# FFN down projection by seven block products instead of eight, with partial outputs added in HBM

## The edit

Down is computed by the same seven-term form as up. The 64 hidden tiles are 32 k pairs and the 16 output tiles eight output pairs; an item is one k pair for one output pair (7 terms x 3 passes = 21 matmuls) and a weight unit holds two items. The items run in 39 rounds: round r works on output pair r mod 8 with up to eight k pairs in a sliding window (1 to 8 in the first rounds, 7 to 1 in the last), so each output pair is met in four or five rounds. The hidden terms of a k pair are formed once, by VectorE and ScalarE, and kept in one of eight slots. At the end of a round the seven terms are combined into one of two output tiles, which GpSimd's queue adds to `x_keep` in HBM with an accumulating DMA; the last two rounds add to a reloaded tile in SBUF instead. The output tiles are loaded back, squared and summed for the final norm. VectorE makes the low parts of the weights, GpSimd none in this stage. All 16 tiles of `X` are stored before the stage, not 10, and the weights are reordered on the host.

```diff
...
-FFN_CHUNKS, CHUNK_TILES = 8, 8
-UP_PAIRS, UP_UNITS, UP_TERMS, KEPT_X = 32, 128, 7, 10
+UP_PAIRS, UP_UNITS, UP_TERMS = 32, 128, 7
+DOWN_PAIRS, DOWN_OUTS, DOWN_UNITS = 32, 8, 128
...
-UNITS = U_FFN + FFN_CHUNKS * 32
+UNITS = U_FFN + UP_UNITS + DOWN_UNITS
...
+DOWN_ROUNDS = DOWN_PAIRS + DOWN_OUTS - 1
+ROUND_PAIRS = [range(max(0, r - DOWN_OUTS + 1), min(DOWN_PAIRS - 1, r) + 1) for r in range(DOWN_ROUNDS)]
+ITEMS = [(r, p) for r in range(DOWN_ROUNDS) for p in ROUND_PAIRS[r]]
+ROUND_OUT = [r % DOWN_OUTS for r in range(DOWN_ROUNDS)]
+ROUND_END = {r: ITEMS.index((r, ROUND_PAIRS[r][-1])) for r in range(DOWN_ROUNDS)}
+MID_ENDS = [r for r in range(DOWN_ROUNDS) if ROUND_END[r] % 2 == 0]
+STEADY = DOWN_OUTS - 1
+FORM_AT = {p: (-3, -2, -1, 1, 3, 6, 9, 12)[p] if p < 8 else 14 + 4 * (p - 8) + 1 for p in range(DOWN_PAIRS)}
+DIRECT = (DOWN_ROUNDS - 2, DOWN_ROUNDS - 1)
...
+
+def form_after(p):
+
+    if p < 8:
+        return U_SEVEN + 4 * SEVEN - 4 + p // 2 + 1
+    return U_DOWN + ITEMS.index((p - 1, p - 8)) // 2 + 1
...
-        HIN = place("hidden_in", [P, CHUNK_TILES, TOK], F32, TB + 14 * T)
-        HT = [[place(f"hidden_split{c}_{k}", [P, 2, TOK], F32R, TB + at * T) for k, at in enumerate(row)]
-              for c, row in enumerate(((22, 24, 26, 48, 50, 52, 54, 56), (0, 2, 4, 6, 8, 10, 12, 58)))]
+        HIN = [place(f"hidden_in{b}", [P, 4, HALF], F32, TB + (42 + 2 * b) * T) for b in range(2)]
+        SLOT_AT = ((14, 18), (21, 25), (48, 52), (55, 59), (62, 66), (28, 69), (0, 4), (7, 11))
+        HA = [place(f"hidden_sums{i}", [P, 4, 2, HALF], F32R, TB + at[0] * T) for i, at in enumerate(SLOT_AT)]
+        HAR = [place(f"hidden_sums_raw{i}", [P, 4, 2, HALF], F32, TB + at[0] * T) for i, at in enumerate(SLOT_AT)]
+        HB = [place(f"hidden_terms{i}", [P, 3, 2, HALF], F32R, TB + at[1] * T) for i, at in enumerate(SLOT_AT)]
...
+        CST = [place("down_out0", [P, 2, TOK], F32, TB + 46 * T),
+               place("down_out1", [P, 2, TOK], F32, ARENA + 32768 + 4 * C_COS)]
...
+        XO = [place(f"x_out{o}", [P, 2, TOK], F32, TB + at * T) for o, at in enumerate((16, 18, 21, 23, 25, 48, 50, 14))]
+        SQO = [place(f"out_squares{b}", [P, 2, TOK], F32, TB + (42 + 2 * b) * T) for b in range(2)]
+        ACO = place("out_square_sum", [P, 2, TOK], F32, TB + 52 * T)
...
+        def acc_stored(r):
+
+            return st_acc[r % 2], (PAGE_ROWS, 0)[r % 2] + 16 * (r // 2 + 1)
+
...
-            sp.wait_ge(t_out, G_MEMO + KEPT_X)
-            sp.dma_start(x_keep, X[:, 0:KEPT_X, :]).then_inc(st_x, 16)
+            sp.wait_ge(t_out, G_MEMO + KD)
+            sp.dma_start(x_keep, X[:, :, :]).then_inc(st_x, 16)
...
+            def load_up_unit(q):
+
+                sp.wait_ge(u_lo, 4 * SEVEN + q + 1)
+                sp.dma_start(UW[:, q % 4, :, :], w_stream[U_DOWN + q]).then_inc(ld_u[q % 4], 16)
+
+            def load_hidden(p):
+
+                if p >= 2:
+                    sp.wait_ge(h_lo, 2 * p - 2)
+                sp.wait_ge(st_h, 16 * (p + 2))
+                sp.dma_start(HIN[p % 2][:, :, :], h_keep[:, 2 * p:2 * p + 2, :].rearrange("p d (h n) -> p (d h) n", h=2))\
+                    .then_inc(ld_hin[p % 2], 16)
...
+            def load_x_out(o, r):
+
+                k = OUT_ORDER.index(o)
+                sp.wait_ge(*acc_stored(r))
+                if k >= 2:
+                    sp.wait_ge(*x_out_loaded(OUT_ORDER[k - 2]))
+                sp.dma_start(XO[o][:, :, :], x_keep[:, 2 * o:2 * o + 2, :]).then_inc(ld_xo[k % 2], 16)
...
-            for s in range(2):
-                sp.wait_ge(u_lo, 4 * SEVEN + 1 + s)
...
-            sp.wait_ge(st_h, 16 * (UP_PAIRS + 1))
-            with sp.Fori(0, FFN_CHUNKS - 1) as c:
-                sp.wait_ge(h_lo, c * CHUNK_TILES + CHUNK_TILES)
-                sp.dma_start(HIN[:, :, :], h_keep[:, bass.ds(c * CHUNK_TILES + CHUNK_TILES, CHUNK_TILES), :])\
-                    .then_inc(ld_h, 16)
-                with sp.Fori(0, 4) as i:
-                    for s in range(4):
-                        load_unit(c * 16 + i * 4 + (U_DOWN + 4 + s), s, c * 16 + i * 4 + (U_DOWN + 5 + s))
-            load_units(UNITS - 12, 12)
...
+            for q in range(4, DOWN_UNITS):
+                load_up_unit(q)
...
+                for p in range(4, DOWN_PAIRS):
+                    if q == FORM_AT[p - 2] + 5:
+                        load_hidden(p)
...
+            sp.wait_ge(w_used, U_DOWN + (ITEMS.index((33, 26)) // 2 + 1))
+            for o, r in ((5, DIRECT[0]), (6, DIRECT[1])):
+                load_x_out(o, r - DOWN_OUTS)
+            for o in (2, 3, 4):
+                load_x_out(o, DOWN_ROUNDS - DOWN_OUTS + 1 + o)
...
-            pool.wait_ge(u_sum_lo, 4 * SEVEN)
-            pool.sem_inc(w_lo, 4 * SEVEN)
-            with pool.Fori(U_DOWN // 4, UNITS // 4) as i:
...
+            pool.wait_ge(st_x, 16)
+            for r in range(DOWN_ROUNDS):
+                if r in DIRECT:
+                    continue
+                o = ROUND_OUT[r]
+                pool.wait_ge(u_ev, 7 * (SEVEN + r) + 14)
+                pool.dma_start(x_keep[:, 2 * o:2 * o + 2, :], CST[r % 2][:, :, :], accum_op=ALU.add)\
+                    .then_inc(st_acc[r % 2], 16)
...
+            def hidden_terms_hi(p):
...
+                nc.scalar.copy(HB[i][:, :, 0, :], HIN[p % 2][:, 1:4, :]).then_inc(h_hi, 1)
...
+            def hidden_sums_hi(p):
...
+                nc.scalar.copy(HA[i][:, :, 0, :], HAR[i][:, :, 1, :]).then_inc(h_hi, 1)
...
+            def form_hi(q):
+
+                for p in range(DOWN_PAIRS):
+                    if FORM_AT[p] + 1 == q:
+                        hidden_sums_hi(p)
+                    if FORM_AT[p] == q:
+                        hidden_terms_hi(p)
...
-            def down_hi(c, r):
-
-                act.wait_ge(ld_w[r % 4], (c * 4 + (U_SEVEN // 4 + r // 4 + 1)) * 16)
-                act.wait_ge(w_used, c * 16 + (U_DOWN + r - 1))
-                nc.scalar.copy(HL[r % 2][:, 0, :, :], RAW[:, r % 4, :, :]).then_inc(w_hi, 1)
...
+            def down_copies(r):
...
+                for n in range(4):
+                    up_copy(SEVEN + r, n)
...
+            def out_square(k, o):
...
+                dst = SQO[k % 2] if k else ACO
+                nc.scalar.activation(dst[:, :, :], XO[o][:, :, :], ACT.Square).then_inc(o_sq, 1)
+
+            for q in range(DOWN_UNITS):
...
+                    up_blocks_hi(0, n + 1)
+                for r in MID_ENDS:
+                    if ROUND_END[r] // 2 == q:
+                        down_copies(r)
+                if q < DOWN_UNITS - 1:
+                    up_sums_hi(0, n + 1)
...
+                form_hi(q)
+                for r in range(DOWN_ROUNDS):
+                    if ROUND_END[r] == 2 * q + 1:
+                        down_copies(r)
+                if q in OUT_AT:
+                    out_square(OUT_AT.index(q), (7, 0, 1)[OUT_AT.index(q)])
+            for k, o in enumerate((2, 3, 4, 5, 6)):
+                out_square(3 + k, o)
...
+            def hidden_differences(p):
...
+                tt(HAR[i][:, 1:3, 1, :], src[:, 1:3, :], src[:, 0:1, :].to_broadcast([P, 2, HALF]), ALU.subtract)\
+                    .then_inc(h_step, 1)
...
+            def hidden_fifth(p):
...
+                tt(HAR[i][:, 3, 1, :], HIN[p % 2][:, 2, :], HAR[i][:, 1, 1, :], ALU.add).then_inc(h_step, 1)
...
+            def hidden_second(p):
...
+                tt(HAR[i][:, 0, 1, :], HIN[p % 2][:, 3, :], HAR[i][:, 3, 1, :], ALU.subtract).then_inc(h_sum, 1)
+
+            def hidden_terms_lo(p):
...
+                tt(HB[i][:, :, 1, :], HIN[p % 2][:, 1:4, :], HB[i][:, :, 0, :].bitcast(F32), ALU.subtract)\
+                    .then_inc(h_lo, 1)
...
+            def hidden_sums_lo(p):
...
+                tt(HA[i][:, :, 1, :], HAR[i][:, :, 1, :], HA[i][:, :, 0, :].bitcast(F32), ALU.subtract)\
+                    .then_inc(h_lo, 1)
...
+            def form_lo(q):
+
+                for p in range(DOWN_PAIRS):
+                    if FORM_AT[p] + 1 == q:
+                        hidden_terms_lo(p)
+                        hidden_sums_lo(p)
+
+            def form_sums(q):
+
+                for p in range(DOWN_PAIRS):
+                    if FORM_AT[p] == q:
+                        hidden_differences(p)
+                        hidden_fifth(p)
+                        hidden_second(p)
...
-            def down_chunk(c, par):
...
-                for t in range(KD):
-                    x2 = two(X[:, t, :])
-                    dve.wait_ge(w_used, c * 16 + (U_DOWN + t + 1))
-                    tt(x2, x2, down_out(t), ALU.add).then_inc(t_out, 1)
-                    if t % 2:
-                        hidden_lo(1 - par, c * CHUNK_TILES + CHUNK_TILES, t // 2)
...
+            def out_tiles(r):
...
+                return [CST[r % 2][:, d, HALF * h:HALF * h + HALF] for d in range(2) for h in (1, 0)]
...
+            def down_first_out(r):
...
+                if r >= 2:
+                    dve.wait_ge(*acc_stored(r - 2))
```

(227 more changed lines are left out.)

85 lines of the change are left out of this document (46 added, 39 removed).

## What the kernel has to compute

```python
def layer_tail(x, mix, mk, mv, norm_mem_g, w_mem_q, w_mem_o, norm_ffn_g, w_ffn_up, w_ffn_down):
    x = x + mix
    x = x + memory_attend(rms_norm(x, norm_mem_g), mk, mv, w_mem_q, w_mem_o)
    hf = rms_norm(x, norm_ffn_g)
    return x + jnp.square(jax.nn.relu(hf @ w_ffn_up)) @ w_ffn_down
...
    y_prompt = rms_norm(xp, final_norm_g)
    y_sample = rms_norm(xs, final_norm_g)
```

## Baseline

| what | value |
|---|---|
| time, median of 3 runs (lowest to highest) | 2477.86 us (2473.38 to 2486.59) |
| span of the profiled execution | 2476.4 us |
| TensorE busy | 2330.2 us (94%) |
| VectorE / ScalarE / GpSimd busy | 57% / 33% / 28% |
| down matmuls (L2319) | 6144, 776.6 us |
| up matmuls by seven terms (L2269), a mean one | 288 ns, pipelined |
| VectorE's ReLU pass in the up stage (L1690), mean | 721 ns |
| GpSimd's low parts of weight units (L479) | 256, 627.0 us, mean 2450 ns |

### One profiled run, no edit

The page is one execution under the profiler, slowest core; times in us unless marked ns, Lnnn a source line. Parts: engine busy times, 40 slices in busy tenths (PEclk is TensorE's granted clock), DMA queues, the critical chain, the costliest instruction groups (busy, mean ns, idle before and its releaser), DMA issues.

```text
span 2476.4 us, 47375 instructions
## 1 busy us (share of the span) xinstructions
PE 2330.2 (94%) x18227; PEld 2270.3 (92%) x18227; DVE 1409.1 (57%) x2002; ACT 813.8 (33%) x1190; POOL 697.3 (28%) x389
## 2 busy tenths in 40 slices
PE   7999998777899989999999999999999999999996
PEld 7999997555799879899999999999999999999996
DVE  5332357676533547988888888884333333333366
ACT  5223332343211334544444444443222222222210
POOL 2434362344244423200000000003443334433342
PEclk9999999899899999999999999999999999999998
DMA  6222242487322241333333333335323333233222
GB/s 235 89 85 91 97 151 99 152 277 251 149 90 88 76 187 61 131 129 129 129 124 125 129 129 125 124 131 209 121 85 121 109 105 121 76 130 128 85 85 89
DMA packets 90179, 312.26 MB, mean 126 GB/s; under 512 B 12449, under 2 KB 28866, under 8 KB 87426
## 3 DMA queue, kind: packets, MB, share of 16 engines
q1 hardware_dynamic: 80208, 276.40, 32.2%
q0 software_dynamic: 6144, 16.79, 2.1%
q10 hardware_dynamic: 3762, 18.21, 1.9%
HBM read 284.40 MB, written 26.94 MB: 126 GB/s over the span
## 4 chain that ended last, share of the span: by engine, by line
PE 60%; issue 24%; POOL 10%; DVE 3%; DMA 2%; SPq 1%; POOLq 0%; ACT 0%; DVEq 0%; ACTq 0%
PE psum L2319 31%; PE psum L2269 25%; POOL hl L479 9%; DMA page_cols<-in_pool_t 1%; SPq L395 1%; PE psum L1824 1%; DMA page_rows<-in_pool_n 1%; PE psum L2101 1%; PE psum L1998 1%; PE psum L2051 0%; DVE x L1811 0%; DVE square L1095 0%; DVE rstd_x L1063 0%; PE psum L2126 0%; PE psum L2289 0%
## 5 line engine op out<-in xcount | busy, mean ns | idle before, releaser
L479 POOL TENSOR_TENSOR hl<-raw,hl 128x1024 fp32r<-128x1024 f32 x256 | 627.0, 2450 | 1660.0 <-ACT hl L1003 1102.3
L2319 PE MATMUL psum<-hidden_split,hl 128*128 128x272 f32 x6144 | 776.6, 289 | 2.0 <-DVE hidden_out L1665 1.7
L2319 PEld LDWEIGHTS psum<-hidden_split,hl 128*128 128x128 f32 x6144 | 776.0, 188 | 2.6 <-DVE hidden_split L1695 1.9
L1824 PE MATMUL psum<-xg,hl 128*128 128x272 f32 x4128 | 528.0, 290 | 31.8 <-DVE xg L1058 20.3
L1824 PEld LDWEIGHTS psum<-xg,hl 128*128 128x128 f32 x4128 | 524.1, 191 | 34.9 <-POOL hl L479 21.5
L1003 ACT CAST hl<-raw 128x1024 fp32r<-128x1024 f32 x128 | 134.9, 1054 | 590.2 <-PE psum L2319 586.0
L1787 DVE TENSOR_TENSOR x<-x,psum 128x544 f32<-128x544 f32 x112 | 80.8, 722 | 400.4 <-PE psum L2319 400.4
L2269 PE MATMUL psum<-x_terms,hl_blocks 128*128 128x272 f32 x1890 | 266.8, 288 | 0.0
L2269 PEld LDWEIGHTS psum<-x_terms,hl_blocks 128*128 128x128 f32 x1890 | 248.8, 188 | 0.0
L529 ACT CAST hl<-raw 128x1024 fp32r<-128x1024 f32 x100 | 104.9, 1051 | 349.4 <-PE psum L1824 269.5
L903 ACT CAST hl_blocks<-up_units 128x768 fp32r<-128x768 f32 x120 | 100.4, 837 | 277.5 <-PE psum L2269 276.4
(11 more groups left out here) (310 smaller groups left out, 2434.1 us busy)
## 6 DMA issues: line engine op xcount, KB each, us to landing
raw<-in_w_stream SPq DMA_DIRECT2D x256, 512.0 KB, 3.5
up_units<-in_w_stream SPq DMA_DIRECT2D x120, 512.0 KB, 3.4
page_cols<-in_pool_t SPq DMA_DIRECT2D x128, 192.0 KB, 5.8
h_keep<-hidden_out SPq DMA_DIRECT2D x32, 544.0 KB, 2.9
page_rows<-in_pool_n POOLq DMA_DIRECT2D x128, 128.0 KB, 4.0
hidden_in<-h_keep SPq DMA_DIRECT2D x7, 2176.0 KB, 7.7
x<-in_x_t ACTq DMA_DIRECT2D x4, 1088.0 KB, 11.8
out<-x SPq DMA_DIRECT2D x8, 544.0 KB, 2.8
```

What stands on the lines that cost most here:

```text
L479: nc.gpsimd.tensor_tensor(HL[s % 2][:, 1, :, :], RAW[:, s, :, :], HL[s % 2][:, 0, :, :].bitcast(F32), ALU.subtract).then_inc(w_lo, 1)
L1824: last = mm(PSUM[:, s + half, 0:HALF], HL[slot][:, wp, blk, :], src[:, xp, k, HALF * half:HALF * (half + 1)], start=start and n == 0, stop ...
L2319: last = mm(PSUM[:, b + half, 0:HALF], HL[t % 2][:, wp, k, :], HT[par][k][:, xp, HALF * half:HALF * half + HALF], start=k == 0 and n3 == 0 ...
```

## Timing with the edit

The edit saved 1.6% of the run time.

| | time, median (lowest to highest) | ratio to before, 95% interval |
|---|---|---|
| before, beside it | 2479.41 us (2473.38 to 2486.59) | |
| after | 2439.2 us (2437.45 to 2440.78) | 0.9844 [0.9827, 0.986] |

The kernel is 1.56% faster, by 40 us; 48 us were forecast. The profiled execution has a span of 2438.9 us.

The account below looks back on a forecast made before the run. The prediction took TensorE's matmul count as the limit, with VectorE narrowly setting the pace in the steady part and more so in the ramp. 101 us gained less 53 lost gave 48 net: 2430 us, range 2393 to 2468.

Parts of the forecast that it names:

- The gain of TensorE: Down projection: 5376 matmuls instead of 6144 take 673 us instead of 774, gaining 101 us if TensorE stays the limit.
- The steady part: Down stage: four units need 21.8 us on VectorE against 21.0 on TensorE; 12 us lost over some 96 units.
- The rival that VectorE's waits would stay as it fills: Down stage: waits for ScalarE's copies and free slots do not shrink; four units 25 us, about 2514 us; slower: chance 0.10.
- The ramp: Seven short rounds and eight pairs to form need about 115 us against 89 us, so 25 us are lost.
- Short rounds: End of the down stage: short rounds, with waits for banks to be evacuated, cost perhaps 8 us.
- The tail: After the last product, 20 us today: late accumulating stores, reloads and squares add about 8 us.
- The accumulating transfer: After the last product: late accumulating stores counted, with reloads and squares, in the about 8 us added.

## Review

### Why the forecast held, and where its sum was off

The main cause of the gain is the smaller number of matmuls. With 48 matmuls a unit put back into the changed kernel, TensorE's loop written out in both, and no other engine's work changed, the time went from 2422.73 to 2512.94 us (one run): 90 us for 768 matmuls, of the 96 us that they take at 8.0 a us. The changed kernel with its loop and 48 a unit took 2520.88 us (one run), 41 us more than the kernel before: all else that the change does, taken together, costs time.

**The gain of TensorE, 101 us forecast.** Right. The stage before lasted 777 us from first to last down product; 5376 matmuls at the full pace are 672 us, 105 us less.

**The steady part (full rounds of eight k pairs), 12 us lost because VectorE has more work (21.8 us for four units) than TensorE (21.0 us).** Wrong, it lost nothing: between 1800 and 1925 us TensorE did 1000 matmuls without a gap while VectorE was busy for 121 of 125 us. The failing step is the sum of means: ends of instructions overlap, so that the 21.8 us of four units take 20.3 us of VectorE's time (97% of 21.0). The forecast saw this overlap in the up stage (18.1 us busy where the means give 19.3) and did not carry it through: scaled by it, 21.8 us are 20.4, below TensorE's 21.0, and no loss follows. The rival that VectorE's waits would stay as it fills (25 us for four units) fell with it.

**The ramp (the short rounds at the start of the stage), 25 us.** The size was right, 25 us, but partly by luck, since the cause was only half right. It was put down to VectorE's sum of work, 115 us against 89 us of products, and VectorE was busy for 113 of the first 118 us. Yet with 20 us of that work left out the kernel took only 9 us less, and with 48 us left out only about 11. Counted by products, the ramp still lacked 14.5 us then, with VectorE busy for 80 of 118 us. In the trace that remainder lies at the hand-over between the first rounds, which have few products to hide it: one wait of 4.5 us for the first combine of the first down round was there in all these runs, and the products behind it ran at a granted clock of 0.50. That this is the whole of it is not shown, and what would shorten it was not tried.

**The loop of TensorE's program, not in the forecast.** The forecast put it at nothing; this is the largest error, 17 us. Down runs its steady part as three passes over 32 units written out. At each branch back TensorE stood for 5.2 and 7.2 us, and the next twelve matmuls took 2.88 us instead of 1.65, at a granted clock of 0.50. With the loop written out straight and nothing else changed, the kernel took 2422.73 us, 16.5 us less. The Trainium skill, "Runtime: NRT & Kernel Launch", Instruction fetch mechanics, says that prefetch is sequential and that a taken branch to code outside the held window waits for a fetch, while crossing into the next block in a straight run is mostly hidden. The traces agree in where the gaps lie: at the two branches, and nowhere in the 96 units written out without a branch. The fetch itself shows in no trace here.

**The end.** Short rounds were given 8 us and lost 5. The tail, what follows the last down product, was given 8 us more and took 14 more: 36.2 us against 22.4. (The 20 us that the forecast took for the kernel before count from the norm's products, not from the last down product.) Some 11 of the 14 us pass before the norm's products, which start 13.4 us after the last down product instead of 2.5: behind the last round's combines and its add into the reloaded output tile stand five sums of squares over 128x1088 (6.9 us). The other 3 us are these products themselves, eight matmuls instead of four, 4.0 us instead of 1.15, at a granted clock of 0.50 where it was 1.00 before; TensorE had stood for 2.5 us then and for 13.4 us now. What follows them takes 18.7 us in both kernels. This is read from the traces alone; no run took the tail apart.

**The accumulating transfer** was feared only at the tail. With plain stores in its place the stage took 756.4 us against 756.6, though each transfer landed 2.6 us earlier: it is off the path, which fits that its tile is needed again only two rounds later.

Together: 105 - 25 - 17 - 5 - 14 = 44 us, and from the first down product to the end the two traces differ by 43 us. The measured 40 us hold some us of difference ahead of the stage, which varies by up to 15 us from one profiled execution to another; whether part of it belongs to the change is not shown. Forecast were 101 - 25 - 12 - 8 - 8 = 48. Two errors, 12 us too many for VectorE and 17 us too few for the loop, nearly cancel; the tail takes 6 us more, and the gain and the short rounds give 7 back. That the sum came so close to the measured time is therefore luck in part.

### What to carry to other kernels

Where an engine is full, count its instructions first: the gain followed the count, and the price lay at the edges, in the ramp of short rounds, in the tail and at the loop's branches. A second engine at a summed 104% by means can still keep up, since the means overlap; compare its busy share in the nearest stage with the sum of means there, and scale by that. Look at the branches of every loop in a full engine's program: here two branches back over a body of 32 units cost 17 us beside a gain of 40, while the up stage's loop over four units shows no gap.

### What the runs showed of the hardware

- A branch back over 32 units of TensorE code (1344 matmuls) cost 5.2 and 7.2 us of gap, in two steps with a single weight load between, and about 8 to 9 us each with the slow matmuls behind it (granted clock 0.50). With 48 matmuls a unit the same branch cost one gap of 2.0 to 2.3 us before the matmuls, and the clock stayed at 1.00. What decides between one step and two, for instance where the loop's first instruction lies in the code, was not tried. The up stage's loop over four units (168 matmuls) shows no gap at its branches: TensorE was busy for 75.0 of the 75 us from 1600 to 1675 us.
- An accumulating transfer of 544 KB into HBM took 6.4 us from issue to landing, a plain store at the same place 3.8 us; GpSimd was busy for 0.85 us instead of 0.53 with issuing it.
- From 1800 to 1925 us TensorE stayed without a gap beside a VectorE that was busy for 97% of the time and fed it in every unit.
